# Memory turned on the chip, U by products, and a new order of buffers in a hybrid decoder layer

**Profiler page.** One profiled execution on the slowest core, in us unless ns is written; L12 is line 12 of the kernel. 1 busy time (PEld: TensorE's weight loads), 2 busy tenths in 40 slices (PEclk: granted clock), 3 DMA queues, 4 the chain that ended last, 5 costly groups with the idle time before them and its releaser, 6 DMA issues.

```text
span 359.3 us, 5351 instructions; the slowest of 8 cores (354.7 to 359.3 us)
## 1 busy us (share of the span) xinstructions
PE 340.6 (95%) x2153; PEld 208.7 (58%) x2153; DVE 171.6 (48%) x411; ACT 116.3 (32%) x215; POOL 26.0 (7%) x28
## 2 busy tenths in 40 slices
PE   6699999999999999999799999999999999998784
PEld 3588885666678886997367863637353433341111
DVE  3596699698781998643656722222311200000004
ACT  2747812232145113844657910123112201010100
POOL 3550000000000000000134400000000000000000
PEclk9689999999999999999899999999999999999898
DMA  7995199956840999999999999999999999999970
GB/s 196 308 314 182 8 261 107 390 191 199 273 153 4 298 253 325 312 339 338 332 314 317 346 339 299 330 345 335 326 306 331 337 322 336 292 336 343 330 263 31
DMA packets 32985, 98.44 MB, mean 274 GB/s; under 512 B 7400, under 2 KB 9064, under 8 KB 32704
## 3 DMA queue, kind: packets, MB, share of 16 engines
q1 hardware_dynamic: 32192, 95.02, 85.1%
q10 hardware_dynamic: 768, 3.08, 2.7%
HBM read 94.81 MB, written 0.26 MB: 265 GB/s over the span
## 4 chain that ended last, share of the span: by engine, by line
PE 79%; DMA 13%; DVE 4%; ACT 2%; issue 1%; SPq 0%; POOL 0%
PE bank L1106 72%; DMA slot<-w_fout 10%; PE bank L1134 4%; DMA slot<-w_u 3%; PE bank L1267 1%; PE bank L1155 1%; ACT hF L421 1%; DVE bnst L674 1%; DVE wlo L668 1%; PE bank L1250 1%; ACT hHi L396 0%; DVE Tc L668 0%; DVE hF L698 0%; DVE hLo L668 0%; ACT whi L404 0%
## 5 line engine op out<-in xcount | busy, mean ns | idle before, releaser
L1106 PE MATMUL bank<-slot,aT 128*64 128x512 f32 (+2 forms) x352 | 68.3, 538 | 0.1
L1106 PEld LDWEIGHTS bank<-slot,aT 128*64 128x64 f32 x352 | 24.2, 137 | 36.3 <-issue 32.9
L404 ACT ACTIVATE whi<-slot 128x1024 fp32r<-128x1024 f32 x16 | 16.7, 1052 | 50.7 <-PE bank L1106 47.7
L1106 PE MATMUL bank<-slot,sT 128*64 128x512 f32 x88 | 24.1, 653 | 5.8 <-DMA slot<-w_fout 5.7
L1106 PE MATMUL bank<-hHi,whi 128*128 128x512 f32 x64 | 25.7, 402 | 0.0
L1106 PE MATMUL bank<-whi,hHi 128*128 128x512 f32 x64 | 22.7, 422 | 2.9 <-ACT hHi L396 1.9
L1106 PE MATMUL bank<-hLo,whi 128*128 128x512 f32 x64 | 25.0, 391 | 0.0
L1106 PE MATMUL bank<-hHi,wlo 128*128 128x512 f32 x64 | 25.0, 390 | 0.0
L1106 PE MATMUL bank<-slot,hown 128*64 128x512 f32 (+1 forms) x128 | 23.9, 507 | 0.0
L655 POOL TENSOR_SCALAR Sr<-Sr,winv,gates 128x512 f32<-128x512 f32 x16 | 12.3, 768 | 155.5 <-DVE winv L982 155.4
L1012 DVE SCALAR_TENSOR_TENSOR hres<-hres,bank 128x512 f32<-128x512 f32 x3 | 2.1, 688 | 43.2 <-PE bank L1106 43.2
(11 more groups left out here) (252 smaller groups left out, 551.1 us busy)
## 6 DMA issues: line engine op xcount, KB each, us to landing
slot<-w_fin SPq DMA_DIRECT2D x32, 512.0 KB, 19.7
slot<-w_fout SPq DMA_DIRECT2D x22, 512.0 KB, 18.5
slot<-w_finb SPq DMA_DIRECT2D x16, 384.0 KB, 17.0
slot<-w_gms SPq DMA_DIRECT2D x8, 512.0 KB, 16.3
slot<-w_q SPq DMA_DIRECT2D x8, 512.0 KB, 6.9
slot<-w_gmn SPq DMA_DIRECT2D x8, 512.0 KB, 8.0
slot<-w_w SPq DMA_DIRECT2D x8, 512.0 KB, 8.5
slot<-w_nsa SPq DMA_DIRECT2D x8, 512.0 KB, 19.8
```

The costliest lines, as they stand in the source:

```text
L404: act.activation(whi[WHI_OF[c]][:, :], slot[SLOT_OF[tile]][:, :], ACT.Copy).then_inc(w_hi_ready, 1)
L1106: return pe.matmul(o, w, a, start=start, stop=stop)
```

**Starting point.**

- time before, median of 2 runs: 377.47 us (374.48 to 380.46)
- profiled execution, its own time: 361.11 us
- span of its slowest core (core 0): 359.3 us (the cores: 354.7 to 359.3)
- TensorE matmul busy: 340.6 us, 95%
- VectorE busy: 171.6 us, 48%
- ScalarE busy: 116.3 us, 32%
- moved by DMA: 98.44 MB, mean 274 GB/s
- TensorE idle ahead of products of w_fout, waiting for its landings: 5.7 us, 13 waits
- TensorE idle ahead of the transposes of the compressed weights (L1385), waiting for VectorE: 1.9 us, one wait
- chain that ended last: TensorE 79%, DMA 13%, VectorE 4%

**Computes.**

```python
h = layer_norm(x)
u, q, kv_c, kv_s, kv_w, g_nsa, g_mix = split(h @ w_in)        # SEQ 512, D_MODEL 1024
y_ssm = s5_branch(u)        # (B u), associative scan of 32 groups x 64 states, C h + D u, GLU, @ w_o
y_nsa = nsa_branch(q, kv_c, kv_s, kv_w, g_nsa)   # compressed / selected / window attention, 16 heads
#   compressed: blocks of 32 tokens, gelu(flat @ cmp_w1 + b) @ cmp_w2, softmax, gated
mixed = (sigmoid(g1) * y_ssm + sigmoid(g2) * y_nsa) @ w_out
h = layer_norm(ALPHA * h + mixed)                # the first inner norm
h = layer_norm(ALPHA * h + cross_attention(h, mem))           # 4 heads, MEM_LEN 256
h = layer_norm(ALPHA * h + swiglu(h))                         # D_FF 2816
```

**Change tried.** Five parts. (1) The slot table: slots 100, 144 and 148 are no longer offered to the tiles after k3, slots 88, 92 and 197.25 are ordered behind q7 instead of k3, and the two slots 120 and 124 and the first slots 0 and 4 change places around memT, which now lies in slots 0 and 4. (2) The copies into U8 go: TensorE rearranges U1 by 64 products with columns of the identity for each half, after the second kvc tile. (3) memT is no longer loaded: in the first inner norm TensorE transposes memR in four groups of four, and ScalarE copies them. (4) The products of the first token block follow their weights in a finer order. (5) The two last gate tiles, the GLU output, the first three scores and the sso products are issued ahead of the transposes of the compressed weights.

```diff
-FIRST_SLOTS, S5_IN_SLOTS, S5_SLOTS, EVERY = range(-16, 28, 4), (88, 92, 100, 144, 148, 197.25), (108, *range(152, 168, 4)), len(TILES)
+FIRST_SLOTS, S5_IN_SLOTS, S5_SLOTS, EVERY = range(-16, 28, 4), (88, 92, 197.25), (108, *range(152, 168, 4)), len(TILES)
+STATES_IN = used("q", 7) + 0.5
 PLACES = [
-    (0, EVERY, FIRST_SLOTS),
-    (used("k", 3), used("gmn", 3), (100,)),
-    (used("k", 3), EVERY, (197.25,)),
-    (used("k", 3), used("gmn", 7), (88, 92)),
-    (used("k", 3), used("gmn", 3), (144, 148)),
+    (0, EVERY, (*FIRST_SLOTS[0:4], *FIRST_SLOTS[6:])),
+    (0, used("wo", 7), FIRST_SLOTS[4:6]),
+    (STATES_IN, EVERY, (197.25,)),
+    (STATES_IN, used("gmn", 7), (88, 92)),
     *((used("v", b), EVERY, (48 + 4 * b, 64 + 4 * b)) for b in range(4)),
     (used("v", 3), EVERY, (40, 44)),
     (used("gmn", 3), EVERY, S5_SLOTS),
     (used("w1", 0), EVERY, (28,)),
     (used("w1", 0), used("xq", 7), (112,)),
     (used("w1", 0), used("gmn", 7), (116,)),
...
-    (used("w2", 0), used("sso", 3), (120, 124)),
+    (used("w2", 0), EVERY, (120, 124)),
...
-    (used("xv", 0), EVERY, range(120, 136, 4)),
+    (used("xv", 0), EVERY, (*FIRST_SLOTS[4:6], 128, 132)),
...
-SAME_COUNT = {104: 88, 136: 144, 140: 148, 168: 100, 172: 92}
+SAME_COUNT = {104: 88, 172: 92}
...
-    FREED_BY.append(_by)
+    FREED_BY.append(int(_by))
...
-                if c == FREED_BY.index(used("kvc", 0)):
-                    sp_.wait_ge(u1_ready, 4)
-                    for half in range(2):
-                        sp_.dma_start(U8[:, :, 4 * half:4 * half + 4, :], U1[half:P:2, :, :, :]).then_inc(u1_moved, 16)
...
-                if SLOTS[r] in S5_IN_SLOTS and FREED_BY[c] == used("k", 3):
+                if SLOTS[r] in S5_IN_SLOTS and FREED_BY[c] == used("q", 7):
                     sp_.wait_ge(o_ready, 1)
                     sp_.wait_ge(s_done, 4)
...
-            for j in range(4):
-                act.wait_ge(s5_turned, UT_TURNED + j + 1)
-                copy(UT[:, 8 * j:8 * j + 8, :], bank[2 + j][:, :].rearrange("p (g n) -> p g n", g=8)).then_inc(ut_ready, 1)
+                if t == 1:
+                    for j in range(4):
+                        act.wait_ge(s5_turned, UT_TURNED + j + 1)
+                        copy(UT[:, 8 * j:8 * j + 8, :], bank[2 + j][:, :].rearrange("p (g n) -> p g n", g=8)).then_inc(
+                            ut_ready, 1)
             for t in range(4):
...
+            act.wait_ge(w_used, used("gmn", 7))
+            act.activation(gate_nsa[:, :], bank[0][:, :], ACT.Sigmoid).then_inc(mix_gates_ready, 1)
             act.wait_ge(tc_ready, 1)
             act.activation(Tc[:, :, :], Tc[:, :, :], ACT.Exp).then_inc(pc_ready, 1)
-            act.wait_ge(w_used, used("gmn", 7))
-            act.activation(gate_nsa[:, :], bank[0][:, :], ACT.Sigmoid).then_inc(mix_gates_ready, 1)
...
-                if s == 4:
-                    act.wait_ge(w_used, used("sso", 3))
-                    act.dma_start(memT[:, :, :], I["memT"]).then_inc(mem_landed, 16)
-                elif s == 12:
...
+            def memory_copy(n):
+                act.wait_ge(mem_turned, n + 1)
+                if n == 0:
+                    act.wait_ge(w_used, used("wo", 7))
+                copy(memT[:, 2 * n:2 * n + 2, :], bank[XQ_OUT[n % 2]][:, :].rearrange("p (k m) -> p k m", k=2)).then_inc(
+                    memT_ready, 1)
+
             turned_rows(1)
+            memory_copy(0)
+            memory_copy(1)
             deviation(1)
+            memory_copy(2)
+            memory_copy(3)
             turned_rows(2)
             turned_rows(3)
 
...
-            dve.wait_ge(u1_moved, 32)
+            dve.wait_ge(s5_turned, UT_TURNED + 4)
...
+            dve.wait_ge(y_turned, 2)
+            tt(yT[:, :, :].rearrange("p (e j) t -> p j e t", e=2), gT[:, :, :].rearrange("p (e j) t -> p j e t", e=2),
+               bank[6][:, 0:4 * OWN].rearrange("p (j e t) -> p j e t", j=2, e=2), ALU.mult).then_inc(yT_ready, 1)
...
+                if s == 2:
+                    dve.wait_ge(cturned, 1)
+                    dve.tensor_copy(PTc[:, :, :], bank[7][:, 0:2 * P].rearrange("p (k n) -> p k n", k=2)).then_inc(
+                        ptc_ready, 1)
...
             input_products(0, 0, 4)
             turn_window(1)
-            input_products(0, 4, KT)
-            low_products(0)
-            low_weight_products(0)
+            low_products(0, 0, 4)
+            input_products(0, 4, 6)
+            low_weight_products(0, 0, 4)
+            input_products(0, 6, KT)
+            low_products(0, 4, KT)
+            low_weight_products(0, 4, KT)
...
-            pe.wait_ge(u1_ready, 4)
-            pe.wait_ge(u1_moved, 32)
-            for j in range(4):
-                for g in range(8 * j, 8 * j + 8):
-                    last = pe.transpose(bank[2 + j][:, NCH * (g % 8):NCH * (g % 8) + NCH],
-                                        U8[:, g, :, :].rearrange("p j c -> p (j c)"), ident[0:NCH, 0:NCH])
-                last.then_inc(s5_turned, 1)
+                if t == 1:
+                    pe.wait_ge(u1_ready, 4)
+                    for j in range(4):
+                        for g in range(8 * j, 8 * j + 8):
+                            for half in range(2):
+                                last = mm(bank[2 + j][64 * half:64 * half + 64, NCH * (g % 8):NCH * (g % 8) + NCH],
+                                          U1[:, g, :, :].rearrange("p r c -> p (r c)"), ident[:, half:P:2], True, True)
+                        last.then_inc(s5_turned, 1)
...
+            packed("gmn", own, 0, KT, 6, 8)
...
+            turn(gsig, 6, 2).then_inc(y_turned, 1)
...
+            score(0)
+            score(1)
+            pe.wait_ge(mix_gates_ready, 3)
+            score(2)
+            pe.wait_ge(yT_ready, 1)
+            packed("sso", lambda k: yT[:, k, :], 4, 4)
+
+            pe.wait_ge(csum_ready, 1)
+            pe.wait_ge(tc_ready, 1)
+            for k in range(2):
+                last = pe.transpose(bank[7][:, P * k:P * k + P],
+                                    Tc[:, 4 * k:4 * k + 4, :].rearrange("p m n -> p (m n)"), ident)
+            last.then_inc(cturned, 1)
+
+            def halves(n):
...
+            def turn_memory_keys(n):
+
+                if n >= 2:
+                    pe.wait_ge(memT_ready, n - 1)
+                for j in range(4):
+                    k, kt = 2 * n + j // 2, j % 2
+                    last = pe.transpose(bank[XQ_OUT[n % 2]][:, P * j:P * j + P], memR[:, kt, P * k:P * k + P], ident)
+                last.then_inc(mem_turned, 1)
+
             packed_turned("wo", 1, WO_OUT, mixed)
+            pe.wait_ge(mem_landed, 16)
+            turn_memory_keys(0)
+            turn_memory_keys(1)
             norm_products(1)
-            keep_clock(bank[XQ_OUT[0]][:, 0:256], 4)
+            turn_memory_keys(2)
+            turn_memory_keys(3)
+            keep_clock(bank[WO_OUT][:, 0:256], 2)
             turn_stream(1, 2, 0)
-            keep_clock(bank[XQ_OUT[0]][:, 0:256], 1)
+            keep_clock(bank[WO_OUT][:, 0:256], 1)
+            pe.wait_ge(memT_ready, 4)
 
...
-            pe.wait_ge(mem_landed, 32)
...
-    s["memT"] = np.ascontiguousarray(a["mem"][0].T.reshape(KT, P, MEM).transpose(1, 0, 2))
```

More of the change, by code:

```diff
@@ L152 @@
 LN_BANKS = (1, 1, 2, 1)
-SCORE_BANKS, TURN_BANKS, PV_BANKS = (0, 1, 5), (2, 3, 7), (6, 4)
+SCORE_BANKS, TURN_BANKS, PV_BANKS = (1, 5, 0), (2, 3, 7), (6, 4)
 NSA_OUT, WO_OUT, XQ_OUT, XV_OUT, XO_OUT = (0, 5), 6, (0, 5), (0, 5), 1
@@ L164 @@
 TURN, PV = 3, 5
-SSO_AT = 2
 UT_TURNED, WST_TURNED, M7_TURNED = 0, 4, 12
@@ L228, in build @@
     U1 = at("U1", [P, NG, 4, GC], 96)
-    U8 = at("U8", [NCH, NG, CH, GC], 80)
     UT = at("UT", [P, NG, NCH], 104)
@@ L268, in build @@
     aT = [at(f"aT{i}", [P, 4, 2, OWN], 88 + 2 * i) for i in range(2)]
-    memT = at("memT", [P, KT, MEM], 120)
+    memT = at("memT", [P, KT, MEM], 0)
     memR = at("memR", [P, 2, D], 128)
@@ L298, in build @@
         rows_landed, mem_landed = [sem(f"rows_landed{n}") for n in range(2)], sem("mem_landed")
+        mem_turned, memT_ready = sem("mem_turned"), sem("memT_ready")
         rows_spread = sem("rows_spread")
-        u1_moved, m_moved, xc_landed, out_stored = sem("u1_moved"), sem("m_moved"), sem("xc_landed"), sem("out_stored")
+        m_moved, xc_landed, out_stored = sem("m_moved"), sem("xc_landed"), sem("out_stored")
         dve_step = sem("dve_step")
@@ L314, in build @@
         y_done, y_ready, y_turned, g_ready = sem("y_done"), sem("y_ready"), sem("y_turned"), sem("g_ready")
-        glu_biased, glu_sig, glu_turned, yT_ready = sem("glu_biased"), sem("glu_sig"), sem("glu_turned"), sem("yT_ready")
+        glu_biased, glu_sig, yT_ready = sem("glu_biased"), sem("glu_sig"), sem("yT_ready")
         bias_landed = sem("bias_landed")
@@ L573, in _ @@
                     row_exp(s)
-                if s == 4:
-                    act.wait_ge(w_used, used("sso", 3))
```

(32 more changed lines are left out.)

**Outcome.** Run time went down by 2.0%.

The changed kernel takes 0.980 of the time of the kernel before (95% interval 0.977 to 0.983): some 7.1 us of 362.7 us. The median of all its executions is 355.97 us. The two times of before known ahead (377.47 us in the median) were of executions in which some cores had a lower granted clock; such executions are left out of every ratio and of the times given with the experiments, and in those compared here the kernel before took 361.4 to 363.6 us. Timed a second time, on the chip of the experiments, the changed kernel took 0.984 (0.977 to 0.990), some 6 us less.

The account below looks back on a forecast made before the run. The weight stream was taken to bound the end, TensorE nearly full: stream 4.8 - 1.3 + 3.2 - 1.5 = 5.2 us earlier, TensorE 4.7 us, so about 5 us of 359, 1.4%; on 377.5 us that gives 372 us, range 361 to 378.

Parts of the forecast that it names:

- forecast of 5 us less: Whole kernel: the slower of weight stream (5.2 us earlier) and TensorE (4.7 us) sets it, about 5 us of 359, 1.4%.
- The weight stream sets the end, so count how far forward it moves: At the kernel's end, through two landings of w_fout: the stream was claimed to bound, with TensorE idling 5.7 us before them.
- Three tiles in the hole are worth 4.8 us: Ahead of the state products: three w_w tiles, 1.5 MB, go out early, 4.8 us at 330 GB/s.
- the hole: Stretch between w_gmn issues at 95.74 us and w_w at 114.56 us; DMA share 0.33 at 100 to 120 us.
- After it three slots are open instead of nine, 1.3 us off: Behind the state products, until the first v tile is used some 5.5 us later: fewer open slots cost the stream 1.3 us.
- The 1 MB of memT no longer loaded is worth 3.2 us: Weight stream: dropping the 1 MB load of memT was claimed to bring the stream 3.2 us forward.
- TensorE's later arrival costs the stream 1.5 us: At the state products: 64 products replace 32 transposes of 2.16 us, delaying the stream some 1.5 us.
- The saving by the reordered first products: First token block: finer product order saves TensorE time before the state products; deducted within the 1.5 us delay, no separate size.
- The 1 MB of U copies lies ahead of the hole and brings nothing: Before the idle DMA stretch: removing the 1 MB U8 copies was claimed to gain the stream nothing.
- TensorE can give about 4.7 us, and the slower of the two sets the sum: TensorE: 5.7 and 1.9 us of waits, less 1.5 for U and 2.4 for memory transposes, plus 1: 4.7 us.
- On 377.5 us that is 372 us: Whole kernel: the gain of 1.4%, about 5 us of 359, applied to the earlier measured time of 377.5 us gives 372.
- the two outcomes that the forecast held likeliest: Whole kernel: within 2% of the time before, chance 0.60, and faster by over 2%, chance 0.33.

**Why the forecast of 5 us less came out at 7 us.**

The main cause of the gain is that three 0.5 MB tiles of compression weights now travel in a stretch where the DMA engines lay idle, waiting for the state products. With that wait alone put back in the changed kernel, the time rises from 0.980 of the kernel before to 0.996, 5.8 of the 7.1 us gained; the changed kernel had 0.984 on the chip where this was timed, and by that it is 4.7 us of 6. The second cause is that two slots stay open to the stream between the last w_sso tile (the output weights of the state-space branch) and the end of the output products, because memT was moved out of them. With memT turned on the chip as in the change, but kept in its old place, the kernel takes 356.74 us against 353.14 us, 3.6 us. Taken out of the changed kernel one at a time, the two come to more than the whole gain (8.3 to 9.4 us against 6 to 7.1), which fits a lead that is worth something only where slots can hold it. Put in one after the other they come out right: the slot order alone, in the kernel before, gave 0.7%, and the place of memT 0.9 points more, 1.6 of the 1.6 to 2.0% measured.

Point by point:

- *The weight stream sets the end, so count how far forward it moves.* Right. Holding back three loads with no change to any engine's work cost 4.7 to 5.8 us, and 2.3 us more work for TensorE (the memory transposes done twice) left the ratio at 0.984, where the changed kernel had 0.984 on that chip. TensorE is close behind, though: with that work it set the end on three of eight cores.
- *Three tiles in the hole are worth 4.8 us.* Right in the mechanism and near in size: 4.7 to 5.8 us by the ratios, and 1.3 to 2.0 MB, 3.8 to 6.1 us at 330 GB/s, by the stream at 320 us in the traces.
- *After it three slots are open instead of nine, 1.3 us off.* Wrong, and this step had no row behind it. The slots 100, 144 and 148 that the change withdraws were offered only until the fourth gmn tile, which has its place ahead of every w_w tile, so no w_w tile ever used them. Both kernels issue six w_w tiles and then wait for the first v tile. The penalty is zero.
- *Missed: a lead has to be stored.* The forecast followed the stream at the hole and at the end, and not between. With the slot order alone in the kernel before, the gain was 0.7% and not 1.3%: 1.45 MB of lead at 116 us had shrunk to 0.33 MB at 220 us, since the first w_xv tile (values of cross-attention) had to wait for the second w_nsa tile (output of the attention branch) to be used, and was issued at 207.24 us where the changed kernel issued it at 187.61 us. The DMA share at 200 to 210 us fell to 0.71 in the mean of the cores.
- *The 1 MB of memT no longer loaded is worth 3.2 us.* Near in size (with it loaded again 0.989 against 0.980 or 0.984, so 3.2 or 2.1 us), wrong in mechanism. The size was luck: the megabyte itself was nearly free, since it travelled in a stretch in which the weights had no slot (the DMA share was 0.89 on core 7, where it was 0.67 with memT turned on the chip but in its old place). The gain was the slots that memT had held, which the forecast did not count.
- *TensorE's later arrival costs the stream 1.5 us.* Right, near in size: 64 products took 3.92 us where 32 transposes took 2.23 us, and with copies and transposes put back the kernel took 352.31 us against 353.14 us, and 1.2 us less in the mean of the eight cores. The saving by the reordered first products, which the forecast had taken off, isn't seen: with copies and transposes put back the w_gmn tiles were issued at 92.6 us in the mean of the cores, as in the kernel before.
- *The 1 MB of U copies lies ahead of the hole and brings nothing.* Right: the same run, with the copies back, was not slower.
- *TensorE can give about 4.7 us, and the slower of the two sets the sum.* Too small a term, since the whole came to 7.1 us (some 6 us in the second timing). The two kinds of wait that it named did shrink: the wait ahead of the transposes of the compressed weights (1.9 us) is gone, with one of 0.8 us ahead of the sso products in its place, and the waits for w_fout fell from 4.5 to 9.4 us on the eight cores to 2.0 to 5.7 us, and to 0.2 to 2.6 us in a second profile of the changed kernel. What else TensorE gained was not isolated. The scores and the sso products ahead of the compressed weights' transposes were not tried alone.
- *On 377.5 us that is 372 us.* The base was the wrong step: the kernel before took 361.4 to 363.6 us in the executions compared, and its profiled execution, at 361.11 us, already lay outside the 374.48 to 380.46 us that the base came from. On the base of 377.5 us the measured ratio gives 370 us, inside the stated range of 361 to 378 us; the time of 355.97 us lies below it, for this reason above all. The forecast ratio, 0.986, lies just beyond the interval measured (0.977 to 0.983), and inside that of the second timing (0.977 to 0.990). The measured 2.0% lies on the bound between the two outcomes that the forecast held likeliest.

In the windows from 220 to 320 us, the mean of the cores was 318 to 336 GB/s with the DMA engines busy throughout. The Trainium skill, "DMA: Bandwidth & Descriptors", section "Where 436 GB/s comes from", puts the share of one core in the memory's bandwidth at about 358 GB/s. The traces agree in these windows, where no core moved more than 344 GB/s over 20 us; in the kernel before core 0 moved 409 GB/s over 8 us, while the others moved 248 to 355 GB/s, so it is not a ceiling for one core at every moment.

**What to carry to other kernels.**

Where the weight stream ends last, look for every stretch in which the DMA share falls, and at what its issuing queue waits for: in an in-order queue one tile with a late slot holds up all tiles behind it, so give the next tiles the slots that come free first, and the slots with an extra condition to later ones. Then follow the lead to the end: it lasts only while there are free slots, and a buffer held for an operand used later can cost more than the bytes of that operand. Check a slot table by listing which tile takes which slot, not by counting the entries.

**What was not expected of the hardware.**

A core's stream isn't held to the 330 GB/s of the full stretches. In the trace of the kernel before, cut into 40 slices from 60 to 140 us (2 us each), core 0 moved 408 to 412 GB/s over some 8 us from 64 us on, after the U copies had landed, with weights under way:

```profile
GB/s 122 198 408 412 408 408 279 373 90 8 262 317 207 14 201 293 375 190 244 195 301 285 0 0 8 0 8 0 94 381 246 336 332 297 267 264 182 217 259 410
```

The other seven cores moved 248 to 355 GB/s from 64 to 72 us, and all eight 312 GB/s in the mean. So the cores divided what they moved unevenly; whether core 0 was faster because others drew less wasn't tried.

The U copies are slow for their size, too, but where they lie no cost is seen. In the kernel with the copies put back, core 0 moved this from 52 to 58 us, with the engines counted as more than fully busy (a share of 1.43):

```profile
52.00:58.00 6.00, 6.00 (x28) 4.08 (x25) 5.54 (x19) 0.15 (x1) 0.00 (x0) 1.00 1.43 105
```
